# Interleaving the tokens of the one-hot products in PSUM

### Which function is being tuned?

```python
def token_block(ht):
    ...                                   # two top-16 lists a head, e1 and e2 (0..127)
    expert = e1 * PEER_NKEYS + e2
    g = jax.nn.softmax(top_s.astype(jnp.float32), axis=-1).astype(ht.dtype)
    act = jax.nn.gelu(jnp.einsum('thkd,td->thk', u_tab[expert], ht))
    return jnp.einsum('thk,thkd->td', g * act, v_tab[expert])
```

### Which lines change?

The products of token j write every fourth number of the bank, from number j on, where they wrote 128 neighbouring numbers. ScalarE then reads the bank in its own order and writes, for each e1, four neighbouring numbers of `stage` (16 bytes) at a step of 128 bytes, where it wrote single numbers at a step of 128 bytes.

```diff
         def evacuate_g(n):
...
             act.wait_ge(k.g_out, n + 1)
-            nc.scalar.activation(k.stage[:, ch % 2, :, at:at + HOTS].rearrange("p e t -> p t e"),
-                                 ps[:, 4 + n % 2].rearrange("p (t e) -> p t e", t=HOTS), ACT.Copy, scale=1.0 / W_UP).then_inc(k.g_evac, 1)
+            nc.scalar.activation(k.stage[:, ch % 2, :, at:at + HOTS],
+                                 ps[:, 4 + n % 2].rearrange("p (e t) -> p e t", t=HOTS), ACT.Copy, scale=1.0 / W_UP).then_inc(k.g_evac, 1)
...
         def weights_by_token(n):
...
             for j in range(HOTS):
                 at = n % PER_BATCH * HOTS + j
-                o = ps[:, 4 + n % 2, j * P:(j + 1) * P]
+                o = ps[:, 4 + n % 2].rearrange("p (e t) -> p t e", t=HOTS)[:, j]
                 mm(o, k.hot2[m % 2][:, at], k.hot1h[m % 2][:, at], start=True, stop=False)
                 ins = mm(o, k.hot2[m % 2][:, at], k.hot1l[m % 2][:, at], start=False, stop=True)
```

### What does the profiler show before the change?

The page is one execution under the profiler, slowest core; times in us unless marked ns, Lnnn a source line. Parts: engine busy times, 40 slices in busy tenths (PEclk is TensorE's granted clock), DMA queues, the critical chain, the costliest instruction groups (busy, mean ns, idle before and its releaser), DMA issues.

```text
span 1746.6 us, 22141 instructions
## 1 busy us (share of the span) xinstructions
PE 1612.3 (92%) x8149; PEld 1328.8 (76%) x8149; DVE 1325.4 (76%) x2045; ACT 721.6 (41%) x1249; POOL 1025.6 (59%) x622
## 2 busy tenths in 40 slices
PE   3899999987899999997799999997999999999994
PEld 1345576733789999997799999996778888888883
DVE  3395477227423999999978888827799999999997
ACT  2002122420324434332599999933233333433331
POOL 1500264002002678785577778867789989899863
PEclk9998969999999999998899999998999999999997
DMA  7766200361411577775689999998999999999971
GB/s 247 275 215 125 26 2 1 95 218 42 145 54 39 184 260 254 262 272 187 214 324 352 368 371 337 365 387 312 376 358 375 385 380 375 368 386 376 370 267 49
DMA packets 221974, 436.55 MB, mean 250 GB/s; under 512 B 40893, under 2 KB 135722, under 8 KB 220330
## 3 DMA queue, kind: packets, MB, share of 16 engines
q1 hardware_dynamic: 178410, 299.85, 49.0%
q0 software_dynamic: 36864, 134.23, 21.2%
q10 hardware_dynamic: 6592, 1.05, 0.4%
HBM read 377.28 MB, written 56.62 MB: 248 GB/s over the span
## 4 chain that ended last, share of the span: by engine, by line
PE 28%; DVE 19%; DMA 9%; ACT 7%; issue 3%; SPq 1%; POOL 1%; POOLq 0%; DVEq 0%; ACTq 0%
PE ps L1568 8%; PE ps L1569 8%; PE ps L1570 8%; DMA u_raw<-in_peer_uT 6%; ACT hot1h L1477 3%; DVE junk L1629 2%; ACT stage L1485 2%; DMA a_in<-act_scr 2%; ACT uth L1449 1%; DVE eq L1702 1%; DVE eq L1704 1%; DMA v_raw<-in_peer_v 1%; DVE cand L1666 1%; DVE route L1705 1%; DVE idx L1664 1%
## 5 line engine op out<-in xcount | busy, mean ns | idle before, releaser
L1428 POOL TENSOR_TENSOR utl<-u_raw,uth 128x1024 fp32r<-128x1024 f32 x128 | 317.3, 2481 | 229.5 <-ACT uth L1449 228.5
L1544 PE MATMUL ps<-h2h,uth 128*128 128x384 f32 x1024 | 350.6, 342 | 12.0 <-POOL utl L1428 7.6
L1438 POOL TENSOR_TENSOR vl<-v_raw,vh 128x1024 fp32r<-128x1024 f32 x128 | 312.2, 2440 | 57.0 <-ACT vh L1449 55.1
L1546 PE MATMUL ps<-h2h,utl 128*128 128x384 f32 x1024 | 345.0, 337 | 0.0
L1545 PE MATMUL ps<-h2l,uth 128*128 128x384 f32 x1024 | 344.9, 337 | 0.0
L1568 PE MATMUL ps<-vh,wh 128*128 128x512 f32 x768 | 302.0, 393 | 14.9 <-DVE wl L1753 11.1
L1570 PE MATMUL ps<-vh,wl 128*128 128x512 f32 x768 | 301.2, 392 | 0.0
L1569 PE MATMUL ps<-vl,wh 128*128 128x512 f32 x768 | 301.1, 392 | 0.0
L1748 DVE TENSOR_TENSOR w_f<-a_in,g_in 128x384 f32<-128x384 f32 x128 | 207.7, 1623 | 57.2 <-DMA a_in<-act_scr 56.6
L1449 ACT ACTIVATE vh<-v_raw 128x1024 fp32r<-128x1024 f32 x128 | 135.6, 1059 | 233.2 <-DMA v_raw<-in_peer_v 187.9
L1544 PEld LDWEIGHTS ps<-h2h,uth 128*128 128x128 f32 x1024 | 194.5, 190 | 13.2 <-POOL utl L1428 8.6
(11 more groups left out here) (345 smaller groups left out, 2469.8 us busy)
## 6 DMA issues: line engine op xcount, KB each, us to landing
u_raw<-in_peer_uT SPq DMA_DIRECT2D x128, 512.0 KB
v_raw<-in_peer_v SPq DMA_DIRECT2D x128, 512.0 KB
w_ada<-in_w_ada SPq DMA_DIRECT2D x12, 2048.0 KB, 9.5
act_scr<-acts SPq DMA_DIRECT2D x64, 384.0 KB
g_scr<-stage SPq DMA_DIRECT2D x12, 2048.0 KB
g_in<-g_scr SPq DMA_DIRECT2D x32, 768.0 KB
a_in<-act_scr SPq DMA_DIRECT2D x64, 384.0 KB
w_q<-in_peer_w_query SPq DMA_DIRECT2D x8, 1024.0 KB, 6.9
```

Of the source, the lines that this page charges most:

```text
L1428: tt(k.utl[b % 3][:, :, :].rearrange(f3), k.u_raw[:, b % 4].rearrange(f3), k.uth[b % 3][:, :, :].bitcast(F32).rearrange(f3), ALU.subtract) ...
L1438: tt(k.vl[:, n % 4], k.v_raw[:, n % 4], k.vh[:, n % 4].bitcast(F32), ALU.subtract).then_inc(k.vl_done, 1)
L1544: mm(o, hi, k.h2h[:, kt, SP:T], start=(kt == 0), stop=False)
L1546: ins = mm(o, lo, k.h2h[:, kt, SP:T], start=False, stop=(kt == DK - 1))
```

### What were the times without the change?

| what | value |
|---|---|
| time, median of 3 (range) | 1755.15 us (1752.37 to 1760.42) |
| profiled execution: its time, its span | 1748.41 us, 1746.6 us |
| TensorE matmul busy, whole span | 1612.3 us (92%) |
| ScalarE busy, whole span | 721.6 us (41%) |
| stretch with the one-hot products | 861 to 1147 us |
| in it: TensorE matmul busy, ScalarE busy | 281.51 us, 268.18 us of 286 |
| in it: granted TensorE clock | 1.00 |
| in it: DMA engines busy, by stretches of 29 to 47 us | 0.78 to 0.99 |

### What did the forecast say?

The prediction took TensorE to bound the stretch: 1755 us plus 42 us for stepped products less 8 us of returned waits gave 1789 us, taken as 1782 us since the weight load may hide part; 8 times in 10 between 1742 and 1799.

### Did it help?

Run time went up by 1.5%.

The changed kernel takes 1778.59 us (median of 4 runs, 1777.26 to 1783.09) where the one before takes 1754.19 us: the ratio is 1.0154, 95% interval 1.0128 to 1.018. It is slower by 24.4 us.

What follows compares the result with a forecast made beforehand.

Steps and rivals of the forecast that it cites:

- TensorE bounds the stretch: In the stretch where the change acts, TensorE's matmuls cover 281.51 of 286 us at a granted clock of 1.00.
- The stepped write costs twice the time, 42 us: On TensorE, as a bound, each of 768 products with stepped output costs another 0.055 us, 42 us in all.
- the chance given to a slower kernel: For the whole kernel, slower by over 0.5% was given a chance of 0.54.
- The weight load beside it may hide part: On TensorE, the weight load beside a product may hide part of the added time; 1782 taken instead of 1789.
- the 1789 us of the sum: Whole kernel: 1755 us plus 42 us for stepped products, less 8 us given back on TensorE.
- The copy falls to about 0.66 us: ScalarE's copy of a bank of 512 numbers falls from 1152 ns to near 660 ns when written in runs of four.
- Eight us come back on TensorE: Around the groups of products, TensorE gets back 8 us of idle time, part of it spent until ScalarE's copy.

Runs made afterwards that it cites:

- ScalarE's half alone: Against the kernel before, ScalarE reads the bank at a step of 128 numbers and writes runs of four; products write 128 neighbouring numbers as before; 1744.19 us, ratio 0.9964.

### Why was the prediction right, and where its sizes were off?

The changed kernel took 1778.6 us where 1782 us were predicted and 1754.2 us measured before. The main cause of the slower kernel is that TensorE, which sets the pace of this stretch, writes each column to a PSUM position whose neighbour it does not write next. A product of 128 columns then costs 0.109 us instead of 0.056 us, 768 times. With that stepped write alone, and ScalarE's copy as slow as before, the kernel took 1778.6 us, the same as the whole change; with ScalarE's new writing order alone it took 1744.2 us against 1751.8 us before.

Point by point:

- **TensorE bounds the stretch.** Held. Its matmuls covered 279.5 of 284 us before and all 314 of 314 us after. The extra matmul time became time of the kernel, while 36 us less busy time of ScalarE shortened nothing.
- **The stepped write costs twice the time, 42 us.** The mechanism and the factor held (0.109 against 0.056 us). The factor was put as a bound, with no row behind it, so that it was met is in part luck; the chance given to a slower kernel was only 0.54. The sum was slightly too large. A whole block with 16 products took 991.72 - 985.79 = 5.93 us in the changed kernel, and 996.93 - 991.80 = 5.13 us in one without a wait before: 0.80 us for 16, or 38 us for 768. The steps at the two ends grew less: the first from 0.07 to 0.08 us, and the one to the next block's first product from 0.03 to 0.07 us. That is most of what lies between 0.80 us and the 0.88 us that 0.055 us each, as predicted, would give for 16. The Trainium skill, PSUM — Partial Sum Buffer, Specifications (TRN2), says that any non-contiguous pattern slows matmuls significantly. The stepped outputs agree (a factor of 1.96); an output in pairs with jumps between them does not, at 0.056 us, and there the measurement decides. It fits the narrower wording of the Trainium skill, Advanced Engine Details and Errata, PSUM Cachelines: every two consecutive elements should be contiguous.
- **The weight load beside it may hide part.** This was the reason given for taking 1782 us rather than the 1789 us of the sum, and no run shows it: the weight load's own record grew with the products, from 98 to 139 ns, and the step still doubled. The prediction gave no size for it; the deduction brought the forecast nearer to the measured time, for a reason that the runs don't bear out, and that too is luck.
- **The copy falls to about 0.66 us.** Too high: 0.588 us. Nothing hung on it.
- **Eight us come back on TensorE.** Of the right size. The 283.7 us of before less what the products cost without waits (314.0 - 38.4 = 275.6 us) leaves 8.1 us of waits, and in the changed kernel they are gone: its matmuls leave no gap. With ScalarE's half alone 6.2 us came back in the profiled stretch and 7.6 us between the medians (95% interval 1.9 to 10.9 us). Beside the stepped products, though, it is not the faster copy that brings them: with the slow copy of 1132 ns they were gone as well, since the longer blocks hide it. The prediction put this gain down to the copy.

So the sum of the stretch is 38.4 - 8.1 = 30.3 us, and the traces show it. The medians lie only 24.4 us apart (26.8 us for the stepped write alone, against 19 other runs of the kernel before). The reason is in the runs that were profiled. That of the kernel before (1748.4 us) is among its fastest: 19 runs of it spread from 1747.5 to 1763.0 us. That of the changed kernel (1783.1 us) is the slowest of its four. The one with the stepped write alone (1779.0 us) is close to its median, and there the account closes: the two profiled runs lie 30.6 us apart, 3.4 us of it since that of the kernel before was faster than its median. All 12 runs of the three kernels with a stepped write lie between 1777.3 and 1783.1 us. What the slower runs of the kernel before wait for isn't in a trace, and stays open.

### What carries over to other kernels?

When tokens have to be interleaved on the way from a matmul to SBUF, let the evacuating engine do it on its reading side: ScalarE read PSUM at a step of 128 numbers for nothing, and only its scattered writes cost. If the matmul must write interleaved, keep at least two neighbouring numbers together, as here, where each pair began at a multiple of 8 bytes; no run shows pairs that begin elsewhere. And before work is shifted from one engine to another, look which of the two is at its limit in that stretch and not over the span: ScalarE was 41% busy in the span and 94% here, but TensorE was the one without slack.

### What did the runs show of the hardware?

- The pace of TensorE's write hung on whether two numbers in turn were neighbours, and not on the distance jumped. A product of 128 fp16 columns into fp32 PSUM took 0.056 us as one run and as pairs 32 bytes apart, and 0.109 us with a step of 8 or of 16 bytes. Overwriting and accumulating products cost the same.
- ScalarE's copy of 128 x 512 fp32 from PSUM to SBUF took 1132 to 1146 ns when it wrote single numbers 128 bytes apart and 586 to 588 ns when it wrote runs of 16 bytes at that distance, whether it read PSUM straight through, at a step of 512 bytes, at a step of 8 bytes, or in pairs of neighbours 1024 bytes apart. The Trainium skill, SBUF — State Buffer, Specifications (TRN2), says that accesses need at least two hits in a line of 16 bytes for full bandwidth; the copies agree, with one number in 16 bytes against four (a factor of 1.95); two in 16 bytes were not run.
- With the new copy beside unchanged products ScalarE was busy for 37 us less in the stretch (232 against 269 us), and the kernel gained only 7.6 us: TensorE reached 276.81 busy us of 278, and the rest had nowhere to go. The row of that kernel, in the columns window and length, busy time of TensorE, its weight loads, VectorE, ScalarE and GpSimd, clock, DMA share and GB/s:

```profile
858.00:1136.00 278.00, 276.81 (x2092) 267.77 (x2091) 239.50 (x220) 232.02 (x574) 208.28 (x128) 1.00 0.96 361
```
